# Cross attention of two layers reordered: keys turned one sample ahead, eight cache places in place of six

### What is the reference?

```python
def _cross_attn(h, mk, mv, w_q, w_o):
    B, T, _ = h.shape
    q = (h @ w_q).reshape(B, T, HX, DHX)
    s = jnp.einsum('bthd,bmhd->bhtm', q, mk.astype(q.dtype)).astype(jnp.float32) * DHX ** -0.5
    p = jax.nn.softmax(s, axis=-1).astype(q.dtype)
    o = jnp.einsum('bhtm,bmhd->bthd', p, mv.astype(q.dtype)).reshape(B, T, HX * DHX)
    return o @ w_o
...
def _trunk(x, pos, mem_k, mem_v, past, W):
...
    for l in range(DEPTH):
        h = _rms(x, W['norm_mix'][l])
        if l % 2 == 0:
...
            y, k_rows, v_rows, s_new = _ab_mixer(h, pos, l, j, W, past_kv, s0)
...
        else:
...
            y, k_rows, v_rows, ik_rows = _c_mixer(h, pos, j, W, past_c)
...
        x = x + y
        x = x + _cross_attn(_rms(x, W['norm_x'][l]), mem_k[l], mem_v[l], W['w_xq'][l], W['w_xo'][l])
        f, conv_state = _conv_ffn(_rms(x, W['norm_ffn'][l]), l, W, None if past is None else past['conv'][l])
        x = x + f
...
    mem_h = [_rms(mem_prompt, norm_mem[l]) for l in range(DEPTH)]
    mk_p = [(mem_h[l] @ w_xk[l]).reshape(B, n_mem, HX, DHX) for l in range(DEPTH)]
    mv_p = [(mem_h[l] @ w_xv[l]).reshape(B, n_mem, HX, DHX) for l in range(DEPTH)]
    y_prompt, sp = _trunk(x_prompt, jnp.arange(T), mk_p, mv_p, None, W)
...
    y_sample, ss = _trunk(x_sample, past_len + jnp.arange(Td), [cache_mem_k[l] for l in range(DEPTH)],
                          [cache_mem_v[l] for l in range(DEPTH)], past, W)
```

### Which lines change?

In both layers sample 0's keys are turned ahead of the last block of the query projection, and within the loop the keys of sample b+1 are turned ahead of the scores of sample b. The prompt's first scores begin with the three heads whose queries come from the first three blocks, and wait for the fourth afterwards. The scores of prompt tiles 0 and 1 no longer stand next to each other: the next sample's keys come between. PSUM banks are dealt out anew (`prompt_pair`, `ACROSS`, the alignment after the attention). Two more places of 1 MB, the two buffers of the samples' turned keys, take the last two values: value 6 when the even buffer has been used for the last time (`even_used`), value 7 after the last sample's scores. The fourth key is loaded before the output projection's first weights, once the mixer has finished with its place. Drains that released slots and places become increments on the matmul that follows. The order of ScalarE's and VectorE's work follows, with the copies in another turn (`DADA`, in two places `ADAD`) and the last prompt tile's normalising behind the sample softmax. In the diff below blank lines and most of the unchanged lines are left out.

```diff
     NBANK = 6
-    NP = 6
+    NP = 8
...
-            return PS[:, 1024 * (j % 2):1024 * (j % 2) + 1024]
-        ACROSS = tbank(4)
+            return PS[:, 0:1024] if j % 2 else PS[:, 1536:2560]
+        ACROSS = tbank(2)
...
-        C_PLACES = [C[:, i, :] for i in range(NC_)] + [spare[:, 0:2048], xflat[:, 0:2048], xflat[:, 2048:4096]]
+        C_PLACES = [C[:, i, :] for i in range(NC_)] + [spare[:, 0:2048], xflat[:, 0:2048], xflat[:, 2048:4096],
+                                                       region(7936, 2048), region(14336, 2048)]
+        K_PLACE, V_PLACE = (0, 1, 2, 3, 4, 5, 0, 1), (2, 3, 4, 5, 0, 1, 6, 7)
...
                                        "cq_rot", "ck_rot", "sel_ready", "qs_ready",
-                                       "ik_mean", "ik_root", "ikd_ready", "ik_rot", "iq_rot", "iqd_ready", "srelu_used", "x_half", "x_half_copied")}
+                                       "ik_mean", "ik_root", "ikd_ready", "ik_rot", "iq_rot", "iqd_ready", "srelu_used", "x_half", "x_half_copied",
+                                       "even_used")}
...
-        def caches(slots, *args):
+        def caches(slots, ahead, *args):
...
             at += NW
-            LOADS.extend(run[:NC_] + early + run[NC_:])
+            LOADS.extend(run[:ahead] + early + run[ahead:])
...
         weights("a_in")
-        caches(diff_slots)
+        caches(diff_slots, NC_)
         rest("b_gates", "b_values", "xk0", "xv0", "ab_diff", "ab_out", "xq0")
-        caches(cross_slots, 0)
+        caches(cross_slots, NC_ + 1, 0)
...
         rest("c_out", "xq1")
-        caches(cross_slots, 1)
+        caches(cross_slots, NC_ + 1, 1)
...
             kind, b, _ = CL[n]
-            return (b + NB * (kind[1] == "v")) % NP if kind[0] == "m" else n % NC_
+            return (V_PLACE if kind[1] == "v" else K_PLACE)[b] if kind[0] == "m" else n % NC_
...
                     sp.wait_ge(handoff["kv_stored"], 1)
-                if CL[n][0][0] == "m" and place(n) == NC_:
-                    sp.wait_ge(handoff["cross_open"], int(CL[n][0][2]) + 1)
+                kind, b, _ = CL[n]
+                if kind[0] == "m":
+                    l = int(kind[2])
+                    if (kind[1], b) == ("k", 3):
+                        if l:
+                            sp.wait_ge(handoff["p_copied"], DP + 4 * (NB // 2))
+                        else:
+                            sp.wait_ge(handoff["onorm_done"], len(RULED))
+                    if (kind[1], b) == ("k", 4):
+                        sp.wait_ge(handoff["cross_open"], l + 1)
+                    if (kind[1], b) == ("v", 6):
+                        sp.wait_ge(handoff["even_used"], l + 1)
+                    if (kind[1], b) == ("v", 7):
+                        sp.wait_ge(handoff["s_scores"], XS[l] + 1)
...
-            def feature_block(b, src, who, ready=None, owed=False, owes=False):
+            def feature_block(b, src, who, ready=None, owed=False, owes=False, cache_owed=False):
...
                                     ins.then_inc(w_free, 1)
+                                if cache_owed and first and piece == 0 and k == 0 and e == 1:
+                                    ins.then_inc(c_free, 1)
...
-            def project_features(name, src, who, ready=None, between=None):
+            def project_features(name, src, who, ready=None, between=None, cache_at=None, owes=False):
...
                         between(at)
-                    feature_block(b, src, who, None if at else ready, at > 0, at + 1 < len(ORDER[name]))
+                    feature_block(b, src, who, None if at else ready, at > 0, owes or at + 1 < len(ORDER[name]), at == cache_at)
...
             def cross_and_ffn(l, before):
-                def memory(at):
+                qT, mkT, mv, qz = L["qxT"], L["mkT"], L["mv"], L["qzx"]
+                KTs = [L["mkK"], L["xsK"]]
+                turned = {}
+                def xs_keys(b, whos="DADA"):
+                    k = cache().rearrange("p (m d) -> p m d", m=2)
+                    for g in range(4):
+                        tr_unit(whos[g], [((2 * c + m) * 128, k[:, m, (2 * g + c) * 128:(2 * g + c + 1) * 128])
+                                          for c in range(2) for m in range(2)])
+                    turned[b] = len(tj.who)
+                def beside_queries(at):
...
                         turn_keys(L["mem"])
-                project_features(f"xq{l}", hX, "D", normed(before), memory)
-                pe.drain().then_inc(handoff["cross_open"], 1)
-                qT, mkT, mv, qz = L["qxT"], L["mkT"], L["mv"], L["qzx"]
-                KTs = [L["mkK"], L["xsK"]]
-                def xp_scores(i):
+                        turned["m"] = len(tj.who)
+                    if at == 3:
+                        turned["q"] = len(pj.who)
+                        xs_keys(0)
+                project_features(f"xq{l}", hX, "D", normed(before), beside_queries, cache_at=3, owes=True)
+                def xp_scores(i, heads=range(H), releases=()):
                     s = prompt_pair(i)
-                    if i > 1:
-                        pe.wait_ge(handoff["p_copied"], XP[l] + i - 1)
-                    for h in range(H):
+                    releases = list(releases)
+                    for h in heads:
...
                                      mkT[:, 2 * h + c, :], start=c == 0, stop=c == 1)
-                    ins.then_inc(handoff["p_scores"], 1)
+                            if releases:
+                                ins.then_inc(releases.pop(0), 1)
+                    return ins
...
-                def xp_values(i, heads):
+                def xp_values(i, heads, releases=()):
+                    releases = list(releases)
...
                                          start=m == 0, stop=m == 1)
+                                if releases:
+                                    ins.then_inc(releases.pop(0), 1)
...
-                def xs_keys():
-                    k = cache().rearrange("p (m d) -> p m d", m=2)
-                    for g in range(4):
-                        tr_unit("A" if g % 2 else "D",
-                                [((2 * c + m) * 128, k[:, m, (2 * g + c) * 128:(2 * g + c + 1) * 128])
-                                 for c in range(2) for m in range(2)])
-                    pe.drain().then_inc(c_free, 1)
-                    return len(tj.who)
-                def xs_scores(b, turned):
-                    wait_tr(turned)
+                def xs_scores(b, owed=True):
+                    wait_tr(turned[b])
...
                                      start=b % 4 == 0 and c == 0, stop=b % 4 == 3 and c == 1, skip_group_check=True)
+                            if owed and c == 0 and h == 0:
+                                ins.then_inc(c_free, 1)
                     return ins
-                def xs_next(b, turned):
-                    xs_scores(b, turned)
-                    return xs_keys()
...
                     ins.then_inc(handoff["s_out"], 1)
-                    pe.drain().then_inc(c_free, 1)
-                keys = xs_keys()
+                pe.wait_ge(proj_dve, pj.count("D", turned["q"]))
+                wait_tr(turned["m"])
+                xp_scores(0, range(3), (w_free, handoff["cross_open"]))
                 pe.wait_ge(proj_dve, pj.count("D", len(pj.who)))
-                wait_tr(keys)
+                xp_scores(0, range(3, H)).then_inc(handoff["p_scores"], 1)
                 tj.use(5, 6, 7)
-                xp_scores(0)
-                xp_scores(1)
+                xs_keys(1)
+                xp_scores(1, range(H), (c_free,)).then_inc(handoff["p_scores"], 1)
                 pe.wait_ge(handoff["qz_ready"], 3 * l + 3)
-                keys = xs_next(0, keys)
+                xs_scores(0, owed=False)
                 probs = xp_probs(0)
-                keys = xs_next(1, keys)
+                xs_keys(2)
+                xs_scores(1)
...
                 probs = xp_probs(1)
-                keys = xs_next(2, keys)
+                xs_keys(3)
+                xs_scores(2)
...
                 xp_values(1, range(H)).then_inc(handoff["p_out"], 1)
-                xp_scores(2)
-                keys = xs_next(3, keys)
-                xp_scores(3)
+                pe.wait_ge(handoff["p_copied"], XP[l] + 1)
+                xp_scores(2).then_inc(handoff["p_scores"], 1)
+                xs_keys(4, "ADAD")
+                xs_scores(3)
+                pe.wait_ge(handoff["p_copied"], XP[l] + 2)
+                xp_scores(3).then_inc(handoff["p_scores"], 1)
                 probs = xp_probs(2)
-                for b in range(4, NB - 1):
-                    keys = xs_next(b, keys)
-                xs_scores(NB - 1, keys).then_inc(handoff["s_scores"], 1)
+                xs_keys(5, "ADAD")
+                xs_scores(4)
+                xs_keys(6)
+                xs_scores(5)
+                xs_keys(7)
+                xs_scores(6).then_inc(handoff["even_used"], 1)
```

(64 more changed lines are left out.)

### What does the profiler show before the change?

The page is one execution under the profiler, slowest core; times in us unless marked ns, Lnnn a source line. Parts: engine busy times, 40 slices in busy tenths (PEclk is TensorE's granted clock), DMA queues, the critical chain, the costliest instruction groups (busy, mean ns, idle before and its releaser), DMA issues.

```text
span 2198.3 us, 37285 instructions
## 1 busy us (share of the span) xinstructions
PE 2085.4 (95%) x15226; PEld 1875.2 (85%) x15230; DVE 1224.4 (56%) x2033; ACT 709.3 (32%) x1087; POOL 272.7 (12%) x241
## 2 busy tenths in 40 slices
PE   8988899999999999999998999899998999999997
PEld 6756797889878999999997577669976999999996
DVE  4467377765353666336634799664443476525652
ACT  5344435423231322112234325443232322212222
POOL 0022003431000000000003235320000100000001
PEclk9999999999999999999998999999999999999998
DMA  5478224323542222222224125632343222222221
GB/s 193 126 257 276 95 77 126 117 80 125 201 138 93 76 84 86 78 79 85 76 76 129 51 77 194 202 118 97 132 163 123 80 82 81 84 80 84 81 78 52
DMA packets 221612, 249.26 MB, mean 113 GB/s; under 512 B 18578, under 2 KB 175644, under 8 KB 221238
## 3 DMA queue, kind: packets, MB, share of 16 engines
q1 hardware_dynamic: 199322, 196.35, 28.0%
q0 software_dynamic: 9872, 28.65, 4.2%
q10 hardware_dynamic: 12248, 21.88, 3.0%
HBM read 233.63 MB, written 13.00 MB: 112 GB/s over the span
## 4 chain that ended last, share of the span: by engine, by line
PE 84%; DVE 6%; ACT 3%; DMA 2%; issue 2%; PEld 1%; SPq 0%; POOL 0%; ACTq 0%; PEldq 0%; DVEq 0%; POOLq 0%
PE PS L844 55%; PE PS L822 10%; PE PS L904 5%; PE PS L1277 1%; PE PS L1292 1%; PE PS L1467 1%; DMA C<-in_cache_diff_k 1%; PE PS L1580 1%; PE PS L1599 1%; DMA W<-in_w_xv 1%; DVE stat L2577 1%; DVE arena L2484 1%; PE PS L1652 1%; PE PS L982 1%; PE PS L1155 1%
## 5 line engine op out<-in xcount | busy, mean ns | idle before, releaser
L844 PE MATMUL PS<-xr_r,WH 128*128 128x288 f32 (+2 forms) x1920 | 570.2, 297 | 0.8 <-POOL W_r L677 0.8
L844 PE MATMUL PS<-hT_r,WH 128*128 128x288 f32 (+2 forms) x1856 | 551.3, 297 | 4.2 <-issue 2.3
L844 PE MATMUL PS<-hT_r,W_r 128*128 128x288 f32 (+2 forms) x1856 | 550.4, 297 | 0.0
L2432 DVE TENSOR_TENSOR W_r<-W,WH 128x1024 fp32r<-128x1024 f32 (+1 forms) x219 | 282.0, 1309 | 339.0 <-ACT WH L1741 338.4
L844 PE MATMUL PS<-arena_r,WH 128*128 128x224 f32 (+2 forms) x1920 | 437.8, 297 | 1.5 <-issue 1.5
L1741 ACT ACTIVATE WH<-W 128x1024 fp32r<-128x1024 f32 (+1 forms) x262 | 266.4, 1034 | 473.3 <-PE PS L844 306.2
L844 PEld LDWEIGHTS PS<-xr_r,WH 128*128 128x128 f32 x1920 | 363.1, 189 | 1.5 <-issue 1.5
L844 PEld LDWEIGHTS PS<-hT_r,WH 128*128 128x128 f32 x1856 | 350.7, 189 | 6.6 <-issue 6.6
L844 PEld LDWEIGHTS PS<-hT_r,W_r 128*128 128x128 f32 x1856 | 350.5, 189 | 0.0
L844 PEld LDWEIGHTS PS<-arena_r,WH 128*128 128x128 f32 x1920 | 324.6, 189 | 2.6 <-issue 2.5
L844 PE MATMUL PS<-arena_r,W_r 128*128 128x288 f32 (+2 forms) x704 | 208.8, 297 | 0.0
(11 more groups left out here) (438 smaller groups left out, 3035.9 us busy)
## 6 DMA issues: line engine op xcount, KB each, us to landing
W<-in_w_ffn_in SPq DMA_DIRECT2D x176, 256.0 KB, 3.3
W<-in_w_ffn_out SPq DMA_DIRECT2D x40, 512.0 KB, 3.4
W<-in_w_in_ab SPq DMA_DIRECT2D x28, 512.0 KB, 3.7
C<-in_cache_mem_k SPq DMA_DIRECT2D x10, 1024.0 KB, 9.1
C<-in_cache_diff_k POOLq DMA_DIRECT2D x32, 256.0 KB, 4.2
C<-in_cache_diff_k SPq DMA_DIRECT2D x32, 256.0 KB, 3.5
C<-in_cache_diff_v POOLq DMA_DIRECT2D x32, 256.0 KB, 5.0
C<-in_cache_diff_v SPq DMA_DIRECT2D x32, 256.0 KB, 4.6
```

The source lines that it names most:

```text
L844: ins = mm(o, w[:, k, c * 128:c * 128 + 128], v(k0 + k)[:, t0:t1], start=opens and first and k == 0 and e == 0, stop=last and k == nk - 1 ...
L2432: v_.tensor_tensor(slot_view(WL, NW, n), slot_view(W, NW, n), plain(slot_view(WH, NV, n)), ALU.subtract).then_inc(lo_done, 1)
```

### How long did it take before?

| | |
|---|---|
| time, median of 3 runs | 2203.29 us (2202.29 to 2204.84) |
| span of the profiled execution, first to last instruction | 2198.3 us, granted TensorE clock 0.981 on average |
| busy shares of the span | TensorE matmuls 95%, weight loads 85%, VectorE 56%, ScalarE 32%, GpSimd 12% |
| the chain that ended last | TensorE 84%, VectorE 6%, ScalarE 3%, DMA 2%, issue 2%, weight loads 1% |
| the same chain by line | L844 (feature projections) 55%, L822 10%, L904 (transposes) 5%, L1277 (prompt scores) 1%, L1292 (prompt values) 1% |
| DMA | 249.26 MB, mean 113 GB/s |

### What did the forecast say?

TensorE was taken to set the time in one stretch per layer, though often idle. Removed waits and slow clock, less small costs, gave about 8 us in layer 0 and 10 us in layer 1, 18 us: 2185 us, range 2177 to 2194.

### Did it help?

Faster: a run takes 1.2% less time than it did.

The changed kernel takes 2172.4 us (median of 4 runs, 2168.36 to 2181.57) against 2203.3 us; the ratio is 0.9876 with a 95% interval of 0.9861 to 0.9891, so 1.2% faster, 24 to 31 us. The span of its profiled execution is 2171.7 us (before 2198.3), its own time 2173.38 us.

What follows compares the result with a forecast made beforehand.

Steps and rivals of the forecast that it cites:

- nothing is given back there: Projections behind the two stretches: none of the gain is given back, since they are bound by TensorE.
- The front gains about 6 us: Front of layer 0: turning sample 0 inside the last query block removes about 4 us of waits and 2 us of clock.
- a wait inside the projection: Query projection: two transpose banks and a busy VectorE may cost 1 us.
- the forecast's 4 us of waits: Front of layer 0, before the first scores: about 4 us of waits removed by turning sample 0 inside the last query block.
- the clock, put at 2 us: Front of layer 0: work at the lower granted clock, 2 us of it removed by turning sample 0 earlier.
- Turning one sample ahead: Loop: takes away the waits for copies before the sample scores, such as 1.36 us; 3 to 4 us a layer.
- the last prompt tile's normalising behind the sample softmax: Last prompt tile: its normalising, now behind the sample softmax, may cost another 1 us.
- The places: Last values: eight places allow early loading, removing the 2.54 us DMA wait of layer 1, less in layer 0, some clock.
- The waits at the entry of the output projection stay: Entry of the output projection: its waits were expected to remain, with no gain there.
- The strongest way to the other side: In-order load queue stalls, last values land late, TensorE waits some 12 us a layer; about 2210 us; slower given 0.04.

### Why the direction was right and the gain was half as large again

The main cause: the change takes away TensorE's stops in a stretch that TensorE bounds. In the two layers together, from the turning of the prompt's keys to the output projection, 29.35 us went, 13.35 us in layer 0 and 16.0 us in layer 1, with the same matmuls; 18 us were forecast, 8 and 10 us. The stretch has three stages: the front up to the first sample score, the loop up to the first sample value, the end up to the output projection. Sixteen transposes, some 2.0 us, move from the loop into the front and are left out of the gains below: 4.3 and 4.5 us in the front, 6.0 us in each loop, 3.1 and 5.5 us in the end. In layer 0 TensorE's idle time in that stretch fell from 11.7 to 3.4 us, in layer 1 from 12.6 to 3.4 us (length less busy time: 108.76 less 97.08 us and 95.41 less 92.04 us in layer 0), and the busy time of the same work from 97.1 to 92.0 us and from 98.8 to 92.0 us. Part of this is the clock, granted at 0.97 and 0.95 in the stretch before and at 1.00 after: with four parts of the change undone, told next, layer 0 kept 1.00 and was busy for 94.15 us, so of its 5.0 us about 2.9 us are clock, and the other 2.1 us went together with the stops. Outside of the two stretches the profiled execution lost 2.7 us, within what these pieces vary by between the traces; that nothing is given back there is neither shown nor disproved.

What each part is worth was measured by undoing it alone in the changed kernel, layer 0 and layer 1: the two added places 3.0 and 5.7 us, the eight drains behind each layer's key transposes made into increments 2.9 and 2.9 us, the keys turned one sample ahead in the loop 2.8 and 2.8 us, the first keys inside the projection 1.4 and 3.1 us. All four undone together cost 8.8 and 14.9 us, 23.7 us, near the sum of the single ones, 24.6 us, though partly by balance: 0.9 us less in each loop, 1.3 us more in the front of layer 1. Of the 29.35 us 5.6 us remain outside of the four: 2.1 us a layer in the loop, told below, and in layer 0 about 2 us in the front, where the clock held with the four undone and had fallen in the kernel before, less 0.8 us in the front of layer 1, where it fell in both.

Point by point, as it was predicted:

- *The front gains about 6 us less 1 us for a wait inside the projection.* Near, 4.3 and 4.5 us against 5 us, partly by luck: the forecast's 4 us of waits are 3.14 us in its own rows (0.37, 2.04 and 0.73 us); the clock, put at 2 us, is worth 2.7 us (below); the 1.24 us inside the projection was foreseen, a wait of 0.80 us in sample 1's transposes was not; and 0.96 us of the gain is two drains, which the sum did not have. Nor is it all the first keys' place: with these put back behind the projection alone the front lost 1.4 us where the clock held and 3.1 us where it fell.
- *Turning one sample ahead gains 3 to 4 us in the loop, and the last prompt tile's normalising behind the sample softmax costs 1 us.* This step failed: 2 to 3 us net were forecast, and each loop gained 6.0 us, which is most of the 11 us by which the whole forecast was short. The order alone was sized near enough: with a sample's scores ahead of the next transposes again, the loop lost 2.8 us. But the 1.36 us, given as an example of such a wait, did not come back in that run; it belongs to the normalising. Two terms were wrong. The drains that freed a place after each sample's transposes were not in the sum: put back, they cost 1.97 us in the loop, about 0.3 us each. And the move of the normalising was put at a cost of 1 us and is a gain: it cost 0.3 us behind the sample softmax, and in the kernel before it stood in VectorE's order ahead of copies that TensorE's transposes needed. VectorE of the kernel before in layer 0 waited 2.32 us for ScalarE's exponentials, normalised for 1.23 us, and only then copied, while TensorE stood for 1.36 us:

```profile
642.95 0.18 DVE L2992 RECIPROCAL stat<-stat 128x4 f32<-128x4 f32 x1 [2.32 <-ACT arena L2131]
643.16 1.23 DVE L2994 TENSOR_TENSOR arena<-arena,stat 128x1024 f32<-128x1024 f32 x1
644.30 1.28 DVE L2484 COPY arena<-PS 128x512 f32<-128x512 f32 x2
```

  With all four parts undone but this order kept, the loop was still 2.1 us shorter than in the kernel before (46.06 and 2.0 us for sixteen moved transposes against 50.19 us). The traces place most of it: the kernel before has five waits over 0.3 us in the loop, 0.69, 0.69, 1.36, 0.69 and 0.69 us, the one with the four undone has three, 0.88, 0.69 and 0.69 us. The 1.36 us went with the last tile's exponentials and normalising, which both moved behind the last sample's copies. The first 0.69 us was a wait for the normalising of prompt tile 0, which is done in time once sample 1's keys are turned between the scores of the first two prompt tiles. No run undid either alone. The first of the five, layer 0 of the kernel before:

```profile
609.92 1.26 PE L904 MATMUL PS<-cst,arena 128*128 128x128 f32 x8 [0.69 <-DVE arena L2994]
```

- *The places remove a DMA wait of 2.54 us in layer 1 and less in layer 0, with some clock behind it.* The mechanism was right, the size too small. Only the last of two waits was counted: in layer 1 there were 0.75 and 2.54 us, in layer 0 0.85 and 1.47 us, and behind the long one in layer 1 sixteen prompt value matmuls took 2.85 us, partly at the lower clock (granted 0.66 from 1679.25 to 1684.30 us), where sixteen more took 1.95 us. The end gained 3.1 and 5.5 us, and with the places taken back it lost 3.0 and 5.7 us. The kernel before, layer 0 in the first two rows, layer 1 in the others:

```profile
662.56 1.07 PE L1324 MATMUL PS<-C,hT 128*32 128x256 f32 x16 [0.85 <-DMA C<-in_cache_mem_v]
665.10 1.07 PE L1324 MATMUL PS<-spare,hT 128*32 128x256 f32 x16 [1.47 <-DMA spare<-in_cache_mem_v]
...
1675.64 1.07 PE L1324 MATMUL PS<-C,hT 128*32 128x256 f32 x16 [0.75 <-DMA C<-in_cache_mem_v]
1681.23 2.85 PE L1292 MATMUL PS<-arena 128*128 128x128 f32 x16 [0.27 <-issue]
```

- *The waits at the entry of the output projection stay.* Right, 0.94 us before and 0.93 us after.
- *The strongest way to the other side was late values through the in-order load queue.* It did not come: in layer 0 of the changed kernel the queue issues the last two values together some 5 us ahead of the first sample value at 650.68 us, where the kernel before issued its last one at 658.36 us, 2 us behind its first sample value at 656.32 us. The load queue (columns start, length, instruction), the changed kernel in the first two rows, the kernel before in the last:

```profile
641.00 3.40 SPq L600 DMA_DIRECT2D C<-in_cache_mem_v  x2
644.51 1.23 SPq L600 DMA_DIRECT2D arena<-in_cache_mem_v  x2
...
658.36 0.37 SPq L597 DMA_DIRECT2D spare<-in_cache_mem_v  x1
```

The clock needs its own word, because it was given 2 us in the front of layer 0 and "some" elsewhere. In the kernel before the mean granted clock was 0.75 between the projection and the first prompt score of layer 0, so a part of it ran at 1.2 GHz, and 0.82 in the same stretch of layer 1; up to the first sample score it was 0.77 in both. With its front waits filled by transposes that nothing reads, the kernel before kept the full clock there and the fronts were 2.7 and 2.9 us shorter, though nothing else had changed; so of the front's gain of 4.3 and 4.5 us more than half can be clock. The Trainium skill, page "TensorE: Matmul & The Clock Gate", section "What's actually happening", says of the gate: "the default state is throttled, and activity releases the throttle"; the filled waits are in line with it, 7.14 us in place of 8.98 us for thirty-two score matmuls. But the fall is not certain, and so two filled fronts do not prove that the filling held the clock: with the first keys behind the projection, the same idle of 2.04 us was followed by matmuls at full clock in layer 0 (3.62 us for sixteen) and at a lower one in layer 1 (4.56 us). With the four parts undone the two layers of one profile differed by 3.06 us in the front through this alone.

On the drains the page "PSUM — Partial Sum Buffer" of the Trainium skill, section "Engine vs sequencer instructions", says that a drain "waits for the engine to go fully idle", while an increment on the matmul fires as that instruction completes. The runs give its price here: 0.33 us in the loop for each drain put back (1.97 us over six).

### What carries over to other kernels?

Where one engine bounds a stage, list all of its waits in that stage and sum them, the short ones too: here the many stops of 0.3 to 0.9 us and the drains were worth as much as the long DMA wait that the eye falls on first. A drain used only to release a buffer can be an increment on the next instruction that must follow anyway, and the slowest link of a copy chain may be another operation that stands ahead of the copies in the helper engine's order. Two buffers that have just been used for the last time are free places for the loads that end the stage.

### What did the runs show of the hardware?

A drain of TensorE between transposes and matmuls cost 0.33 us in this loop (1.97 us for six), and the trace shows most of it as 0.26 us of waiting for a copy on another engine, though the drains were all that had come back. Behind waits of TensorE filled with identity transposes the granted clock was 1.00 through the following matmuls, in both layers of the one profile; behind the same idle of 2.04 us unfilled it fell in four fronts of six. With the same instructions and the same waits, with four parts of the change undone, two layers of one execution took 43.21 and 46.27 us for the same front, as the clock fell in the second only.
